# A 64x64-quarter inverse behind two projections, and expert pairs with plain and rounded products in separate runs

## The diff under test

The inverse: the three levels no longer multiply whole 128x128 matrices. At the first two the two 64x64 corners on the diagonal are handled in one row half and one column half each, and at the last level only the lower left quarter is made. The masks of both levels (`LM[:, j]`) are made ahead; the first two projections of head 1, and the transposes of head 0's probabilities, move from behind the scan to before the inverse, while the other two stay behind the scan; `S1 @ qd1` moves ahead of the wait for `R`, and the mean squares use other banks. The experts: the down product of a pair moves behind the gate/up product of the next pair; the transposes of the weighted places are replaced by rounded products of the unweighted places with a rounded identity (two of 128 columns) and with the weights' high and low parts (two of four columns), `drop` becomes a copy, `hid` is transposed at the end of a step. The first pair scatters nothing, and the last pair's down product and scatter follow the loop. The loads of the down weights move accordingly. At the start x is loaded ahead of `w_ab`.

```diff
-    LM = at("LM", [P, H, TT, P], place["AT"])
-    W = at("W", [P, H, TT, P], place["LM"])
-    U = at("U", [P, H, TT, P], place["W"])
-    TI = at("TI", [P, H, TT, P], place["U"])
+    LM = at("LM", [P, 2, H, TT, HALF], place["AT"])
+    W = at("W", [P, H, TT, HALF], place["LM"])
+    U = at("U", [P, H, TT, P], place["LM"] + 8192)
+    inverse = at("inverse", [P, 2, H, TT, HALF], place["U"])
+    TI, UH = inverse[:, 0], inverse[:, 1]
...
@@ SyncE @@
-        sp.dma_start(w_ab[:], w_in_v[:, :, COL["ab"]:COL["ab"] + 16]).then_inc(wab_in, 16)
         for n in range(2):
             sp.dma_start(x_nat[:, :, n * 512:(n + 1) * 512], x_v[:, :, n * 512:(n + 1) * 512]).then_inc(x_in[n], 16)
+        sp.dma_start(w_ab[:], w_in_v[:, :, COL["ab"]:COL["ab"] + 16]).then_inc(wab_in, 16)
...
@@ TensorE, the inverse @@
         attend(0)
+        pe.wait_ge(qk_set, 2)
+        project("qa", 1, bank[0])
+        prob_turn(0)
+        project("ka", 1, bank[1])
         def group(t, g, q):
             return t[:, 4 * (g % 2) + q, g // 2]
         pe.wait_ge(att_vec, 1)
         pe.wait_ge(ga_set, 1)
-        pe.wait_ge(v_set, 1)
         for j in range(GROWS):
+            widest = j == GROWS - 1
             for g in range(4):
-                pe.wait_ge(masked, 4 * j + g + 1)
+                if widest:
+                    pe.wait_ge(inv_vec, 8 + g + 1)
+                else:
+                    pe.wait_ge(masked, 4 * j + 2 * (g // 2) + 2)
+                    if j > 0:
+                        pe.wait_ge(inv_vec, g + 1)
                 if j == 0:
                     pe.wait_ge(u16_in, 8 * 16)
                 else:
-                    pe.wait_ge(inv_vec, 4 * j - 3 + g)
                     pe.wait_ge(inv_act, 8 * j - 3 + g)
                 for q in range(4):
-                    last = mm(bank[g][:, q * P:(q + 1) * P], group(LM, g, q), group(U, g, q), start=True, stop=True)
+                    out = slice(q * HALF, (q + 1) * HALF)
+                    if widest:
+                        last = mm(bank[W_BANK[g]][0:HALF, out], group(N, g, q)[HALF:P, 0:HALF], group(U, g, q)[HALF:P, HALF:P],
+                                  start=True, stop=True)
+                    else:
+                        for rows in halves:
+                            last = mm(bank[W_BANK[g]][rows, out], group(LM[:, j], g, q)[rows], group(UH, g, q)[rows],
+                                      start=True, stop=True)
                 last.then_inc(inv_mm, 1)
             if j == 0:
                 pe.wait_ge(t16_in, 8 * 16)
+                pe.wait_ge(probT_set, 1)
+                pe.wait_ge(v_set, 1)
+                pe.wait_ge(qk_set, 4)
             for g in range(4):
                 pe.wait_ge(inv_act, 8 * j + g + 1)
                 for q in range(4):
-                    last = mm(bank[4 + g][:, q * P:(q + 1) * P], group(TI, g, q), group(W, g, q),
-                              start=True, stop=True)
+                    for rows in halves[0:1] if widest else halves:
+                        last = mm(bank[V_BANK[g]][rows, q * HALF:(q + 1) * HALF], group(TI, g, q)[rows], group(W, g, q)[rows],
+                                  start=True, stop=True)
                 last.then_inc(inv_mm, 1)
             for g in range(4):
-                pe.wait_ge(inv_vec, 4 * j + g + 1)
-                if j < GROWS - 1:
+                if j == 0:
+                    pe.wait_ge(inv_vec, g + 1)
                     for q in range(4):
-                        last = tr(bank[g][:, q * P:(q + 1) * P], group(U, g, q), ident)
+                        for rows in halves:
+                            last = mm(bank[W_BANK[g]][rows, q * HALF:(q + 1) * HALF], group(UH, g, q)[rows], ident[rows, rows],
+                                      start=True, stop=True)
+                    last.then_inc(inv_mm, 1)
+                elif j == 1:
+                    pe.wait_ge(inv_vec, 4 + g + 1)
+                    for q in range(4):
+                        last = tr(bank[W_BANK[g]][0:HALF, q * HALF:(q + 1) * HALF], group(U, g, q)[0:HALF, 0:HALF],
+                                  ident[0:HALF, 0:HALF])
                     last.then_inc(inv_mm, 1)
...
@@ TensorE, the scan and the rest of the second head @@
+        for h in range(H):
+            mm(bank[2 + h // 4][:, (h % 4) * P:(h % 4 + 1) * P], S1[:, h], qd1[:, h], start=h % 4 == 0,
+               stop=False, skip_group_check=True)
         for n in range(2):
             pe.wait_ge(scan_vec, 2 + 4 * (n + 1))
             heads(lambda h, o: mm(o, U[:, h, 1], R[:, h], start=True, stop=True), bank[n], n)
-
-        def second_out(h, o):
-            mm(o, S1[:, h], qd1[:, h], start=True, stop=False)
-            return mm(o, V[:, 1, h], AT[:, 1, h], start=False, stop=True)
-
         for n in range(2):
             pe.wait_ge(scan_act, n + 5)
-            heads(second_out, bank[2 + n], n)
-        for h in range(1, H):
+            heads(lambda h, o: mm(o, V[:, 1, h], AT[:, 1, h], start=False, stop=True, skip_group_check=True),
+                  bank[2 + n], n)
+        pe.wait_ge(vT_set, 1)
+        project("va", 1, bank[1])
+        scores(1)
+        for n in range(4):
+            mean_squares(n)
+        prob_value(0)
+        pe.wait_ge(ga_set, 1)
+        project("ga", 1, bank[3])
+        pe.wait_ge(rms_act, 8)
+        turn_values(1)
+        for h in range(2, H):
...
@@ TensorE, the expert pairs @@
-        def gather(step, into=bank[3]):
+        def gather(step, buffer, into=bank[3]):
             for c2 in range(2):
                 k = 2 * step + c2
                 for n in range(4):
-                    last = mm(into[:, c2 * 256:(c2 + 1) * 256], x1r[:, n // 2, n % 2, k], pick[:, n // 2],
+                    last = mm(into[:, c2 * 256:(c2 + 1) * 256], x1r[:, n // 2, n % 2, k], pick[:, buffer, n // 2],
                               start=(n == 0), stop=(n == 3))
             last.then_inc(gath_done, 1)
-        def scatter(b, part):
-
-            for n in part:
-                t, s, half = n // 4, n // 2 % 2, n % 2
-                last = mm(bank[4 + 2 * t + s][:], drop[:, b, t * P:(t + 1) * P], yr[:, half, s * 512:(s + 1) * 512],
-                          start=False, stop=False, skip_group_check=True)
-            return last
-
-        def pair_step(q, i, m, shared_too=False, gathers=True):
-
-            b, n = m % 2, i * 2 + m // 2
+        def turn_places(b, buffer):
+
+            own = [pick[:, buffer, t, b * P:(b + 1) * P] for t in range(TT)]
+            for t in range(TT):
+                mm(bank[0][:, t * P:(t + 1) * P], own[t], ident_r[:], start=True, stop=True)
+            for t in range(TT):
+                last = mm(bank[0][:, T:T + 4], own[t], wnow[:, buffer, t, :, 2 * b:2 * b + 2], start=(t == 0),
+                          stop=(t == TT - 1))
+            last.then_inc(wp_turned, 1)
+
+        def turn_hid():
+
+            for f in range(2):
+                last = tr(bank[1][:, f * P:(f + 1) * P], hid[:, f], ident)
+            last.then_inc(hid_turned, 1)
+
+        def scatter(b, s):
+
+            for n in range(4):
+                t, half = n // 2, n % 2
+                mm(bank[4 + 2 * t + s][:], drop[:, b, t * P:(t + 1) * P], yr[:, half, s * 512:(s + 1) * 512],
+                   start=False, stop=False, skip_group_check=True)
+
+        def down(b, j, loaded):
+
+            slot = 6 * b
+            pe.wait_ge(hidT_set, j + 1)
+            for a in range(2):
+                pe.wait_ge(exp_in[slot + 3 * a + 2], loaded)
+            for s in range(2):
+                for f in range(2):
+                    for a in range(2):
+                        last = mm(bank[1 + s][64 * a:64 * a + 64, :], hidT[:, f, 64 * a:64 * a + 64],
+                                  ring[:, slot + 3 * a + 2, f * D + s * 512:f * D + (s + 1) * 512],
+                                  start=(f == 0), stop=(f == 1))
+                last.then_inc(down_done, 1)
+
+        def pair_step(q, i, m, shared_too=False, last_four=False):
+
+            b, g, n = m % 2, m // 2, i * 2 + m // 2
             j = q * PAIRS + (i * 4 + m)
+            loaded = q * 256 + i * 32 + g * 16 + 16
             slot = 6 * b
+            gathers = not last_four or m < 2
+            first = not last_four and isinstance(i, int) and i == 0 and m == 0
+            opening = first and shared_too
             for a in range(2):
                 for w in range(2):
-                    pe.wait_ge(exp_in[slot + 3 * a + w], q * 256 + i * 32 + (m // 2) * 16 + 16)
-            opening = shared_too and i == 0 and m == 0
+                    pe.wait_ge(exp_in[slot + 3 * a + w], loaded)
             if not opening:
                 pe.wait_ge(xg_set, q * 64 + n * 4 + 4)
-            pe.wait_ge(hid_set, j + 1)
-            tokens = xg[m // 2][:, b]
+                pe.wait_ge(drop_set, j * 3)
+            tokens = xg[g][:, b]
             for k in range(KC):
                 if opening and k % 2 == 0:
```

(248 more changed lines are left out.)

199 lines of the change are left out of this document (79 added, 120 removed).

## The program it belongs to

```python
# gated DeltaNet, eight heads; the kernel uses chunks of 128 tokens
L = where(strict, (k*beta) @ k.T * decay, 0)
T = inv(I + L)                       # lower triangular, one per head and chunk
u, w = T @ (v*beta), T @ (k*beta*exp(gc))
# scan over the chunks:
v_new = u - w @ S ; o = qd @ S + A @ v_new ; S = S*gl + kd.T @ v_new

# experts: 64, the best 8 of each token
h = silu(x[tok] @ w_gate[e]) * (x[tok] @ w_up[e])     # 1024 -> 256
acc[tok] += wt * (h @ w_down[e])                      # 256 -> 1024
out = acc + swiglu(x, shared)
x = layer_norm(alpha * x + out)
```

## Where the time went without the edit

| what | value |
| --- | --- |
| median of three runs | 896.11 us (895.84 to 897.29) |
| the profiled execution, its time / its span | 896.2 us / 894.4 us |
| TensorE busy | 872.8 us, 98% |
| VectorE / ScalarE / GpSimd busy | 385.0 / 318.2 / 52.3 us |
| chain that ended last | PE 87%, DVE 7%, ACT 2%, issue 2% |
| HBM read | 259.74 MB |
| granted clock | 0.994 |

### Its profile

The page is one execution under the profiler, slowest core; times in us unless marked ns, Lnnn a source line. Parts: engine busy times, 40 slices in busy tenths (PEclk is TensorE's granted clock), DMA queues, the critical chain, the costliest instruction groups (busy, mean ns, idle before and its releaser), DMA issues.

```text
span 894.4 us, 14134 instructions
## 1 busy us (share of the span) xinstructions
PE 872.8 (98%) x5422; PEld 601.3 (67%) x5422; DVE 385.0 (43%) x752; ACT 318.2 (36%) x594; POOL 52.3 (6%) x31
## 2 busy tenths in 40 slices
PE   9999998999999999999999999999999999999995
PEld 8999997999999999765545445454544444444442
DVE  5798987357454555662222122122212221222124
ACT  4755554365555444342212212121212121212122
POOL 2454400000000000100000000000000000000001
PEclk9999999999999999999999999999999999999998
DMA  9866271095649765467899999999999999999981
GB/s 270 228 168 173 68 174 22 1 274 153 185 143 362 225 184 162 163 261 309 358 408 402 392 377 389 420 421 422 422 422 422 422 422 422 422 422 422 421 333 50
DMA packets 134707, 261.92 MB, mean 293 GB/s; under 512 B 14240, under 2 KB 107136, under 8 KB 110080
## 3 DMA queue, kind: packets, MB, share of 16 engines
q1 hardware_dynamic: 132480, 261.08, 79.1%
q10 hardware_dynamic: 2176, 0.13, 0.2%
HBM read 259.74 MB, written 1.44 MB: 292 GB/s over the span
## 4 chain that ended last, share of the span: by engine, by line
PE 87%; DVE 7%; ACT 2%; issue 2%; DMA 1%; SPq 0%; ACTq 0%; DVEq 0%
PE bank L527 25%; PE bank L895 25%; PE bank L938 13%; PE bank L866 7%; PE bank L874 7%; DVE wlo L1379 1%; PE bank L816 1%; PE bank L911 1%; PE bank L721 1%; PE bank L714 1%; PE bank L916 1%; ACT whi L1018 1%; PE bank L858 1%; PE bank L602 1%; DMA x_nat<-in_x 1%
## 5 line engine op out<-in xcount | busy, mean ns | idle before, releaser
L895 PE MATMUL bank<-ring,xg 128*64 128x512 f32 x1024 | 225.2, 592 | 0.0
L895 PEld LDWEIGHTS bank<-ring,xg 128*64 128x64 f32 x1024 | 73.5, 137 | 145.7 <-issue 145.6
L527 PE MATMUL bank<-xhi,whi 128*128 128x256 f32 x576 | 167.8, 291 | 0.7 <-DVE wlo L1379 0.5
L527 PE MATMUL bank<-xhi,wlo 128*128 128x256 f32 x576 | 162.9, 283 | 0.0
L527 PE MATMUL bank<-xlo,whi 128*128 128x256 f32 x576 | 162.8, 283 | 0.0
L1018 ACT ACTIVATE whi<-mixw 128x1024 fp32r<-128x1024 f32 x96 | 101.3, 1057 | 60.7 <-PE bank L527 55.4
L1379 DVE TENSOR_TENSOR wlo<-mixw,whi 128x1024 fp32r<-128x1024 f32 x79 | 102.5, 1303 | 41.6 <-ACT whi L1018 41.4
L938 PE MATMUL bank<-ring,hidT 128*64 128x512 f32 x512 | 116.9, 598 | 0.0
L527 PEld LDWEIGHTS bank<-xhi,whi 128*128 128x128 f32 x576 | 110.2, 191 | 1.8 <-issue 1.1
L527 PEld LDWEIGHTS bank<-xlo,whi 128*128 128x128 f32 x576 | 110.4, 192 | 0.4 <-issue 0.2
L527 PEld LDWEIGHTS bank<-xhi,wlo 128*128 128x128 f32 x576 | 110.2, 191 | 0.0
(11 more groups left out here) (283 smaller groups left out, 918.5 us busy)
## 6 DMA issues: line engine op xcount, KB each, us to landing
ring<-in_w_gate_e SPq DMA_DIRECT2D x64, 1024.0 KB, 9.1
ring<-in_w_up_e SPq DMA_DIRECT2D x64, 1024.0 KB, 11.5
ring<-in_w_down_e SPq DMA_DIRECT2D x64, 1024.0 KB, 10.0
mixw<-in_w_in SPq DMA_DIRECT2D x72, 512.0 KB, 5.1
mixw<-in_w_branch_b SPq DMA_DIRECT2D x8, 512.0 KB, 3.9
mixw<-in_w_branch_a SPq DMA_DIRECT2D x8, 512.0 KB, 3.8
mixw<-in_w_out SPq DMA_DIRECT2D x8, 512.0 KB, 4.3
x_nat<-in_x SPq DMA_DIRECT2D x2, 512.0 KB, 4.9
```

What stands on the lines that cost most here:

```text
L527: last = mm(dst, left[l], right[r], start=start and n == 0, stop=stop and n == 2, skip_group_check=True)
L895: last = mm(bank[0][64 * a:64 * a + 64, :], tokens[:, k, 64 * a:64 * a + 64], ring[:, slot + 3 * a:slot + 3 * a + 2, k * FE:(k + 1) * FE], ...
```

## A guess before measuring

TensorE, 98% busy, was taken to bound nearly all of the kernel. The terms 14 (inverse) + 2 (first pair) + 0.5 (x first) + 5 (pairs) gave 21.5 us off 896.1, so 875 us, range 866 to 887.

## Timing with the edit

Faster: a run takes 0.84% less time than it did.

| what | before | changed |
| --- | --- | --- |
| median | 895.98 us (4 runs) | 888.59 us (4 runs, 888.24 to 889.02) |
| ratio, 95% interval | | 0.9916 [0.9899, 0.9933] |
| profiled execution, time / span | 896.2 / 894.4 us | 888.24 / 886.4 us |

What follows compares the result with a forecast made beforehand.

Steps and rivals of the forecast that it cites:

- part ahead of the experts: Before the expert loop: 14 us off the inverse and about 0.5 us from loading x first.
- the one on the expert pairs: In the expert pairs: fewer changes between plain and rounded products take off 0.2 us for 31 pairs, about 5 us.
- four changes of kind at 0.1 us each: In each expert pair: four of six changes between plain and rounded products go, about 0.45 us.
- the strongest way to slower: Small products cost full weight loads and seams, 1 us a pair; corners run serially: about 910 us; slower at all 0.04.
- The inverse: Ahead of the experts: overlapping corners shrink products to about 12 us, copies and additions hold about 4: 14 us off.
- The small products: In each expert pair: six small rounded products in place of two transposes give back about 0.25 us.
- The first pair without a scatter of zeros: First expert pair: eight scatter products of zeros go, 2 x 1.02 us, counted as 2 us.
- The memory: Expert weight loads: queues just at their limit at 422 GB/s, but slack of about 22 us fits 0.2 us a pair.

Runs made afterwards that it cites:

- the first half alone: Inverse in quarters, moved projections, scan and start changed, on the experts of the kernel before: 879.90 us, ratio 0.9824 to the kernel before.

## Afterwards

### Why the prediction was wrong

The prediction was 875 us, within 866 to 887, for a kernel that took 888.59 against 895.98. Its part ahead of the experts held. The step that failed is the one on the expert pairs: that doing plain and rounded products in two separate runs takes off four changes of kind at 0.1 us each, about 0.45 us a pair, which left a net gain of 0.2. What the runs showed in its place is 0.02 us a pair from the whole regrouping. The small products that it needed cost 0.23, so the pair became 0.2 us longer, 15.07 us instead of 14.86.

**The main cause.** The change as measured is a gain ahead of the experts and a loss in and behind them. With the first half alone the kernel took 879.90 us, 16.2 below the 896.12 that the kernel before took beside it. Adding the expert half brought it up to 888.59, 8.7 us back. The largest part of that is two products of four columns a pair: with them left out the kernel took 882.58 us and the pair 14.84 us, so the two cost 0.23 us a pair, 6.0 us in all (6.7 between the profiled executions).

**The sum, term by term.** In the profiled executions the span shrank by 8.0 us where 21.5 were forecast. Ahead of the experts it was 16.6 instead of 14.5. In the pairs a gain of 7 (5 for the pairs, 2 for the first one) was a loss of 6.3. The tail, not in the sum, lost 2.3. The sum itself was loose in two places: 0.2 us for 31 pairs is 6.2, not 5, and the strongest way to slower, 31 us more against 7 saved, is about 920 us and not 910.

**The inverse: 14 us off predicted, more came, and two errors cancelled.** I took 12 us of products and 4 of copies and additions that hold TensorE, 16 in all. The stretch fell from 27.72 to 14.80 us. The products took 14.55 us, 2.5 more than I said, and only 0.25 us was idle instead of 4. That the sum came out close is luck. What held is the mechanism: the two 64x64 corners overlap, with 0.03 us an instruction where a single corner took 0.06 and a full-size product 0.11. Moving two projections ahead also took away the 2.1 and 1.0 us that TensorE had waited in front of the inverse.

The Trainium skill says that products in different tiles of the array run concurrently (TensorE: Matmul & The Clock Gate, Part 3: Packing small matmuls). The trace agrees, by the 0.03 us against 0.06.

Against this, TensorE lost 2.3 us between 16 and 132 us: a start that was 0.5 us ahead had become one 1.8 us behind. The waits view has 2.2 us of waits for the low parts of weights there, against 0.7 before; that the masks made early on VectorE delay them was not tried by itself.

**Ahead of the experts in all: 14.5 predicted, 16.6 measured.** About 1.4 us of the 16.6 goes with the clock and is not shown to come from the change: in the profile of the kernel before, the granted clock was 0.50 in a stretch of the router in which it is 1.00 in the changed one, and there the products of zeros took 0.43 us each instead of 0.22. First the kernel before, then the changed one:

```profile
378.00:380.00 2.00, 1.52 (x9) 1.26 (x9) 1.63 (x3) 1.48 (x3) 0.00 (x0) 0.72 1.02 430
380.00:382.00 2.00, 2.00 (x8) 1.02 (x7) 0.30 (x1) 1.54 (x2) 0.00 (x0) 0.50 1.01 426
```

```profile
363.00:365.00 2.00, 1.47 (x9) 1.10 (x11) 1.77 (x3) 1.49 (x4) 0.00 (x0) 1.00 1.01 418
365.00:367.00 2.00, 2.00 (x18) 1.79 (x16) 1.25 (x3) 1.48 (x2) 0.00 (x0) 1.00 1.01 426
```

In the 2 us before that stretch TensorE was busy for 1.52 us and the clock stood at 0.72 on average, on its way from 2.4 to 1.2 GHz. In the changed kernel it was busy for 1.47 us there and the clock stayed at 1.00. Why it fell in one profile and not in the other was not tried, and there is only one profile of the kernel before.

**Changes of kind at 0.1 us each: wrong, they are close to free around transposes.** I divided the slack between start times by the number of changes. With the places turned by plain transposes between rounded products, two changes more and every product where it was, the pair took 15.06 us, not 15.25. With the transposes of `hid` put back between rounded products, also two changes more, it took 15.07, 0.01 more at most; but there a second thing changed, as `hid` no longer stands ahead of the gate/up product. In the rows, `hid` takes 0.18 us less between rounded products, while the gather behind it and the scatter at the end of the pair take 0.08 and 0.11 more. So 0.1 us next to a change of kind does show in rows, and the period of the whole pair does not grow by it. I read this as 0.1 us that moves from one line to its neighbour's and that only the steps between the long plain products and the rounded ones really cost, once each in either order. Why it moves was not tried.

**The small products: 0.25 us net predicted, 0.22 measured, by a wrong count.** I spoke of six small products; there are four, two of 128 columns and two of four. The two of 128 columns take 0.17 us where the transposes that they replaced took 0.14. The two of four columns take 0.19 us in the rows and 0.23 by the run without them: 0.11 us each, nearly the 0.12 us of a 256-column product. So the price does not follow the columns. Each product has its own weight load of 128x128, recorded with 0.19 us like those of the gather and the scatter, which is the likely reason; a product of four columns with smaller weights was not tried. The strongest way to slower had this mechanism, but priced at 1 us a pair.

**The first pair without a scatter of zeros: 2 us predicted, 0.4 measured.** From its gate/up product to the next one, and without the down product that moved out, it went from 14.95 to 14.56 us. The scatter's 2 us went, but gather, places and `hid` took longer without it, among them 0.56 us in which TensorE waits for ScalarE's copy of the gathered tokens, which the scatter had covered.

**The tail: not foreseen, 2.3 us.** Nothing in the prediction looked at code that never runs. The overflow passes, jumped over with this input, became longer on VectorE: twelve written-out pair steps where there were eight. VectorE then waited 3.2 us before the last layer norm. With its overflow passes left out, the wait was 0.8 us and on TensorE, the tail fell from 14.9 to 12.5 us and the kernel took 885.69 us. So the block makes the wait. The kernel before, and the one with the first half alone, jump over the shorter block and show no such wait, which points to the length; a block of twelve steps shortened to eight was not tried, and fetching the code behind the jump was not measured by itself.

The Trainium skill says that a taken branch out of the fetched window makes the engine wait for a DMA of the target (Runtime: NRT & Kernel Launch, Instruction fetch mechanics). The run fits that rule by its 2.4 us less of tail, but does not show the fetch.

**The memory: held.** I wrote that 422 GB/s are just at the limit and that the slack would cover a small change. Late in the loop gate weights landed after 9.7 us, 11.9 before, and down weights after 15.3 us, 11.8 before; TensorE never waited for them. With the four-column products left out, and so at 14.84 us a pair, no wait for weights showed either. How far a still faster pair would have been held by the queues was not tried.

### What to carry to other kernels

Don't price a small product by its columns: one of four columns with its own 128x128 weights cost 0.11 us, as much as one of 256. Before grouping products by kind, measure one such change by giving two short ones the other kind where they stand, and judge by the period of the whole loop: a tenth of a microsecond between rows may only have moved from a neighbour. And look at the length of code that is jumped over just ahead of a critical stretch.

### What the hardware showed that was not expected

- 64x64 fp32 products on two diagonal corners of the array came 0.03 us apart, with a recorded 0.22 us each; on one corner they came 0.06 us apart.
- Two transposes between rounded products took 0.14 us up to the next start, in the kernel before and in the changed one with `hid` put back; ahead of a long plain product the same two take 0.31 us, but the gather and the scatter ahead of them are then 0.1 us shorter each.
- With a longer block that is never executed, VectorE's next instruction came 2.4 us later after the start of the last scatter products than with the block left out (4.7 against 2.3 us).
